# Weight tiles stored as two halves and loaded in packets of 4 KB instead of 8 KB

## The diff under test

On the host, each tile of the stream is stored as two halves, each with 128 rows of 4 KB, where it was one block with 128 rows of 8 KB. In the kernel a tile is still one transfer, now with a source of two rows of 4 KB per partition, which lie 512 KB apart. The first and the last tile still go as two transfers; each of their halves is now contiguous in device memory. The view `quarters` of stage has its token halves outermost, so that each of the two slots there is 8 KB in one piece per partition. What is computed, the order of the loads and their waits stay as they are.

```diff
@@ -175,7 +175,7 @@
         stage = sb("stage", [P, KT * T])
-        quarters = stage[:].rearrange("p (i t c) -> p i t c", i=4, t=NT)
+        quarters = stage[:].rearrange("p (t i c) -> p i t c", i=4, t=NT)
         raw_ring = sb("raw", [P, RAW_SLOTS, 4, CH])
@@ -363,20 +363,18 @@
-                tile = wstream[n].rearrange("p (k c) -> p k c", c=CH)
                 if n == TILES - 1:
-                    sp.dma_start(raw[slot[n]][:, 0:2], tile[:, 0:2]).then_inc(last_first, 16)
-                    sp.dma_start(raw[slot[n]][:, 2:4], tile[:, 2:4]).then_inc(raw_landed[slot[n]], 16)
+                    sp.dma_start(raw[slot[n]][:, 0:2], wstream[n, 0]).then_inc(last_first, 16)
+                    sp.dma_start(raw[slot[n]][:, 2:4], wstream[n, 1]).then_inc(raw_landed[slot[n]], 16)
                 else:
-                    sp.dma_start(raw[slot[n]], tile).then_inc(raw_landed[slot[n]], 16)
+                    sp.dma_start(raw[slot[n]], wstream[n].rearrange("i p c -> p i c")).then_inc(raw_landed[slot[n]], 16)
...
-            first = wstream[0].rearrange("p (k c) -> p k c", c=CH)
             sp.dma_start(mem_quarter[0][:, 0:512], memT[0, :, 0:512]).then_inc(memT_first, 16)
-            sp.dma_start(raw[0][:, 0:2], first[:, 0:2]).then_inc(raw_first, 16)
+            sp.dma_start(raw[0][:, 0:2], wstream[0, 0]).then_inc(raw_first, 16)
             sp.dma_start(mem_quarter[0][:, 512:1024], memT[0, :, 512:1024]).then_inc(memT_landed[0], 16)
-            sp.dma_start(raw[0][:, 2:4], first[:, 2:4]).then_inc(raw_landed[0], 16)
+            sp.dma_start(raw[0][:, 2:4], wstream[0, 1]).then_inc(raw_landed[0], 16)
@@ -1318,7 +1316,8 @@
-        return np.concatenate(parts), gate_w, np.ascontiguousarray(vec), order
+        by_half = np.concatenate(parts).reshape(TILES, P, 2, 2 * CH).transpose(0, 2, 1, 3)
+        return np.ascontiguousarray(by_half), gate_w, np.ascontiguousarray(vec), order
```

## What the kernel has to compute

```python
D_MODEL = 2048; SEQ = 256; DEPTH = 1
D_FF = ((8 * D_MODEL // 3 + 255) // 256) * 256      # 5632

for l in range(DEPTH):
    xn = rms_norm(x, attn_norm[l])
    proj = xn @ w_in[l]
    (g_q, g_k, g_v, g_r, g_f, g_b, n_q, n_k, n_v, m_q) = jnp.split(proj, split_points, axis=-1)
    y_gla = gla_group(g_q, g_k, g_v, g_r, g_f, g_b, ...)
    y_na = natten_group(n_q, n_k, n_v, ...)
    y_mem = memory_group(m_q, mem, mem_norm[l], mem_wkv[l], ...)
    x = x + jnp.concatenate([y_gla, y_na, y_mem], axis=-1) @ w_out[l]
    h = rms_norm(x, ffn_norm[l])
    gate, up = jnp.split(h @ ffn_w13[l], 2, axis=-1)
    x = x + (jax.nn.silu(gate) * up) @ ffn_w2[l]
```

## Baseline

| | before |
|---|---|
| time, median of 3 runs | 574.71 us (573.86 to 574.96) |
| the profiled execution's own time | 574.28 us |
| span of its slowest core | 572.0 us (the 8 cores: 567.3 to 572.0) |
| TensorE matmul busy | 486.2 us, 85% |
| VectorE, ScalarE busy | 117.5 us, 130.5 us |
| moved by DMA | 188.41 MB in 31464 packets, mean 329 GB/s |
| packets under 2 KB, under 8 KB | 3469, 10702 |

### Its profile

How to read it: one execution, slowest core, us unless ns; L and a number is a source line. 1 busy time by engine, 2 the same in 40 slices (tenths; PEclk the granted TensorE clock), 3 DMA queues, 4 the chain that set the end, 5 groups by cost and what they waited for, 6 DMA issues and landing times.

```text
span 572.0 us, 5864 instructions; the slowest of 8 cores (567.3 to 572.0 us)
## 1 busy us (share of the span) xinstructions
PE 486.2 (85%) x2360; PEld 225.5 (39%) x2360; DVE 117.5 (21%) x208; ACT 130.5 (23%) x220; POOL 42.9 (8%) x51
## 2 busy tenths in 40 slices
PE   8999999999999999999987767767576766787676
PEld 4788676465565643343322222212122222222222
DVE  3779733566620121110000000000000000000000
ACT  4767432944523330022000000000000000000010
POOL 1042602211210001000000000000000000000000
PEclk9999999999999999999998999999999999889999
DMA  7999999999999999999999999999999999999993
GB/s 231 334 337 341 345 327 332 344 343 320 328 347 348 345 345 331 322 350 342 341 334 323 345 344 343 334 332 351 343 332 318 344 344 340 347 312 349 346 337 104
DMA packets 31464, 188.41 MB, mean 329 GB/s; under 512 B 3213, under 2 KB 3469, under 8 KB 10702
## 3 DMA queue, kind: packets, MB, share of 16 engines
q1 hardware_dynamic: 31280, 187.65, 97.4%
q10 hardware_dynamic: 158, 0.40, 0.3%
HBM read 187.77 MB, written 0.26 MB: 329 GB/s over the span
## 4 chain that ended last, share of the span: by engine, by line
DMA 50%; PE 45%; DVE 2%; SPq 1%; issue 0%; ACT 0%; DVEq 0%; ACTq 0%
DMA raw<-wstream 37%; PE ps L962 17%; PE ps L955 14%; DMA A_late<-wstream 8%; DMA keys_gla<-wstream 6%; PE ps L1027 3%; PE ps L1209 3%; PE ps L969 2%; PE ps L975 1%; DVE w_lo L729 1%; PE ps L1134 1%; PE ps L989 1%; PE ps L1144 1%; PE ps L1110 1%; PE ps L1040 1%; DVE k_e L854 0%
## 5 line engine op out<-in xcount | busy, mean ns | idle before, releaser
L962 PE MATMUL ps<-raw,x1T_s 128*64 128x512 f32 x384 | 94.8, 615 | 33.9 <-DMA raw<-wstream 33.8
L751 DVE TENSOR_TENSOR hT_s<-ps,silu_g 128x256 f32<-128x256 f32 x11 | 4.7, 425 | 300.8 <-PE ps L969 300.8
L962 PEld LDWEIGHTS ps<-raw,x1T_s 128*64 128x64 f32 x384 | 23.7, 137 | 94.7 <-DMA raw<-wstream 64.4
L955 PE MATMUL ps<-w_hi,A_hi 128*128 128x512 f32 x128 | 52.6, 411 | 2.2 <-DVE w_lo L729 1.6
L729 DVE TENSOR_TENSOR w_lo<-raw,w_hi 128x1024 fp32r<-128x1024 f32 x38 | 49.6, 1312 | 21.8 <-ACT w_hi L500 21.8
L955 PE MATMUL ps<-w_lo,A_hi 128*128 128x512 f32 x128 | 50.0, 391 | 0.0
L955 PE MATMUL ps<-w_hi,A_lo 128*128 128x512 f32 x128 | 50.0, 391 | 0.0
L500 ACT ACTIVATE w_hi<-raw 128x1024 fp32r<-128x1024 f32 x38 | 39.7, 1056 | 24.2 <-PE ps L955 13.2
L962 PE MATMUL ps<-raw,own_x 128*64 128x512 f32 x160 | 39.3, 606 | 0.0
L962 PE MATMUL ps<-raw,hT_s 128*64 128x512 f32 x88 | 23.1, 645 | 12.4 <-DMA raw<-wstream 12.4
L706 ACT ACTIVATE gate_f<-ps,stat 128x512 f32<-128x512 f32 x11 | 7.6, 687 | 110.0 <-PE ps L962 110.0
(11 more groups left out here) (204 smaller groups left out, 509.4 us busy)
## 6 DMA issues: line engine op xcount, KB each, us to landing
raw<-wstream SPq DMA_DIRECT2D x112, 1024.0 KB, 27.8
w_late<-wstream SPq DMA_DIRECT2D x18, 1024.0 KB, 21.7
A_late<-wstream SPq DMA_DIRECT2D x12, 1024.0 KB, 22.7
stage<-wstream SPq DMA_DIRECT2D x10, 1024.0 KB, 33.1
keys_gla<-wstream SPq DMA_DIRECT2D x7, 1024.0 KB, 33.3
k_e<-wstream SPq DMA_DIRECT2D x7, 1024.0 KB, 31.6
memory<-wstream SPq DMA_DIRECT2D x6, 1024.0 KB, 32.5
stage<-memT SPq DMA_DIRECT2D x3, 512.0 KB, 12.0
```

The costliest lines, as they stand in the source:

```text
L955: mm = pe.matmul(ps[:, BANK[c] + t, :], tokens(2 * q + k, part, t), w[:, s, k, :], start=q == 0 and k == 0 and n == 0, stop=q == 7 and k = ...
L962: mm = pe.matmul(ps[k * TQ:(k + 1) * TQ, bank, :], stationary(k), raw[slot[u // 2]][:, 2 * (u % 2) + k, :], start=first, stop=last)
```

## Measured

The kernel now needs 1.4% more time.

The changed kernel takes 582.70 us (median of 4 runs, 581.80 to 583.89) against 574.71 us for the kernel before (median of 3 runs), a ratio of 1.0145 with a 95% interval of 1.0117 to 1.0173. It is slower by 8.0 us.

What follows compares the result with a forecast made beforehand. The prediction took the kernel to be bound by its weight stream: 574.7 us less 3.5 (stage tiles) plus 0.5 (more packets on the other tiles) gives 571.7; it predicted 571.8 us, range 567.5 to 583.

Steps and rivals of the forecast that it cites:

- What bounds the kernel: Whole kernel: bound by its weight stream, DMA engines busy 97.4% of the span; TensorE, busy 85%, idles for weights in the second half.
- Packets of 4 KB alone don't hold an engine below 345, and the later rate is a limit outside the engines, which smaller packets leave nearly alone: Some 165 tiles outside stage, going from 8 KB to 4 KB packets: doubling their packets costs only 0 to 1 us.
- The early 380 GB/s: Window 8 to 16 us, many 4 KB rows landing: 380 GB/s arrived, taken as showing 4 KB packets allow over 345.
- The gain from the stage tiles: Ten stage tiles, 2 KB pieces becoming 4 KB: five pairs' dips lose about 5 us, of which 3.5 us come back.
- The rival: Loss goes by packet: 0.17 us on each of 165 tiles, 28 us, about 599 us in all; chance of slower 0.33.
- case of a quarter of the price: Over the 165 tiles, a quarter of the per-packet loss holds: some 580 us; no chance of its own given.

## Afterwards

### Why the prediction was wrong

The forecast was 571.8 us, 3 us faster, with an even chance of faster; the kernel became 8.0 us slower, 582.7 us, which only the upper end of the range (583) takes in. The main cause: with packets of 4 KB in place of 8 KB every DMA engine spends more time per byte, and the stream of weights, which is never idle and sets the end, falls from 339 to 333.5 GB/s. The run that shows it left every source address as it was and only split the rows of 144 of 175 tiles into two packets, by laying out their slots on the chip in two halves; it took 585.1 us against 576.6 for the same kernel with packets of 8 KB, 8.6 us more, and ran at 333 GB/s. A further kernel, the changed one with packets of 2 KB throughout, took 613.7 us at 316 GB/s.

- **What bounds the kernel: right.** The DMA engines are busy for 0.99 to 1.00 of the long windows of both traces, and the weights are what TensorE waits for. All of the loss is rate of the stream.
- **"Packets of 4 KB alone don't hold an engine below 345, and the later rate is a limit outside the engines, which smaller packets leave nearly alone": this step failed.** It put 0 to 1 us on doubling the packets of some 165 tiles, 0.5 in its sum; splitting the rows of 144 tiles measured 8.6 us. Its two halves are true as observations: with 4 KB an engine set can run at 409 GB/s on one core alone, and with all eight cores running something outside one core's engines holds the stream down (421 GB/s alone, 340 together, with 8 KB). What doesn't follow is that the second hides the cost of the packets. The cost was 2.9% alone and 1.7% with all cores running. A limit read from a rate was taken for a hard ceiling with room below it; as measured, most of the packet's cost stays on top of it (7 of 9 ns, in the table below). The page "HBM Reference" of the Trainium skill, section "Specifications (TRN2)", states about 425 GB/s for a core alone and a share of about 358 for each core of a pair. The traces agree in kind, with 421 and 340. Whoever takes that share for a ceiling that hides everything below it makes the same mistake.
- **The early 380 GB/s was a poor witness.** The prediction took the rate at 8 to 16 us for what packets of 4 KB can reach. It was one core's rate in 8 us just after the start, where packets of both sizes were in flight; the eight cores lay between 303 and 391 GB/s there, 351 in the mean. With nearly all packets at 4 KB or less the same core had 349 and the mean was 339, so 380 GB/s was not what packets of 4 KB give there.
- **The gain from the stage tiles: right in sign, too large.** The ten tiles that land in the buffer stage came in pieces of 2 KB and in five pairs, and the rate of the stream dipped at each pair. The prediction read 5 us of loss from the depth of the dips and gave 3.5 back. With the stage view changed alone, so that those tiles too went in packets of 8 KB, the kernel gained 1.1 us (between 0 and 2.4); what pieces of 4 KB keep of the loss was not measured by itself. Their 3840 extra packets at 8 to 9 ns of one engine, over 16 engines, come to 2 us. The dips were measured against the 345 GB/s beside them, which is what the trace shows there, but without the dips the stream didn't run at 345: from 280 to 400 us it ran at 338 in the mean of the cores with two dips in it, and at 340 without (on another chip). Why the windows beside a dip run higher than a stream of 8 KB throughout isn't settled, nor why the deepest 5 us of a dip (290 in the mean of the cores) lie under the 316 of a kernel with packets of 2 KB throughout.
- **The rival: right in mechanism, too dear.** The prediction's strongest case for the other side let the loss go by packet, at 0.17 us a tile, 28 us in all. The measured price is a little over a third of that: 8.6 us over 144 tiles is 0.06 us a tile. It was too high because it, too, was read from the dips. (Its case of a quarter of the price comes to 578 us by its own sum, not some 580.) It could not be told from the forecast by the trace of before alone, where only one size of packet filled long stretches.

Three further suspects are ruled out. The new addresses (two rows 512 KB apart) are not it, as the kernel that only split the rows into two packets kept the old ones and lost as much. Nor is it that fewer tiles are in flight: the kernel with packets of 8 KB and at most 7 tiles in flight took 576.4 us, as without that limit (576.6), at 340 GB/s. Nor does SyncE issue too slowly: even with packets of 2 KB a tile landed 17.5 us after its issue, the time of some 5 tiles, so the next ones were always waiting in the queue.

What a packet costs, from the rates (16 engines share a core's rate; all cores, 150 to 550 us):

| packets | 8 cores, GB/s | one engine, 8 KB in such packets | one core alone, GB/s | one engine, 8 KB |
|---|---|---|---|---|
| 8 KB | 339.3 | 386 ns | 421 | 311 ns |
| 4 KB | 333.5 | 393 ns | 409 | 320 ns |
| 2 KB | 316.3 | 414 ns | | |

That is some 7 ns for the one extra packet and 28 ns for three with all cores running, and 9 ns for one extra with one core alone. By the times, each against the kernel with packets of 8 KB alone: 8.6 us x 16 engines / 18176 packets = 7.5 ns where rows were split, and for packets of 2 KB throughout, 37.1 x 16 / 66560 = 8.9 ns (one run). For the changed kernel itself, 8.0 us over the kernel before and 1.1 us more over that with 8 KB alone, 9.1 x 16 / 22016 = 6.6 ns, an estimate across two chips. All of them lie between 6 and 10 ns, and each difference of times is uncertain by 1 or 2 us. The Trainium skill ("DMA: Bandwidth & Descriptors", section "Why small descriptors are slow (HBM only)") states a fixed overhead of about 3 cycles for each packet inside the engine. The traces agree that a packet has a cost of its own, 7 to 9 ns, and that it is paid at 4 KB too; whether it is that overhead, they don't show.

### What to carry to other kernels

In a kernel whose DMA engines are never idle, count packets as well as bytes: here each cost about 8 ns of one engine, at 4 KB as at 2 KB, so a kernel that moves 188 MB lost 8 us when its rows were halved. Don't assume that such a cost hides behind a limit shared between cores; try it. And price a disturbance by the time of a kernel without it, not by the depth of its dip against the windows beside it: here the dips read as 5 us and were worth 1.1 (between 0 and 2.4).

### What was not expected of the hardware

- The cost of a packet doesn't vanish under contention: 9 ns extra per 8 KB alone (421 to 409 GB/s) and 7 ns with eight cores (339.3 to 333.5).
- The rate with one size of packet is very even: from 150 to 550 us the eight cores of the changed kernel lie between 333 and 334 GB/s, and those of the kernel with packets of 2 KB between 316 and 317.
- Smaller packets leave fewer tiles in flight: the median time to landing in the ring was 31.7 us with 8 KB alone, 22.6 with 4 KB and 17.5 with 2 KB. Down to 7 tiles that doesn't matter for the rate, as the cap at 7 tiles with 8 KB shows (340 GB/s); with packets of 2 KB there were some 5, which was not tried with 8 KB.
